# Sample compression of a four-layer decoder: float32 products taken as three float32r products of upper and lower parts, a scratch copy of the residual stream in DRAM, and another placing of the five value buffers

## The chip, the cores and the metric

One core of a Trainium2 chip runs the whole program. The metric is device time in microseconds (us) of one execution; the median of several executions is compared. Engines are named as in the profile: PE (TensorE matmul), PEld (its weight load), DVE (VectorE), ACT (ScalarE), POOL (GpSimd), SP (SyncE, which here only issues DMAs). A name with q (SPq, ACTq) is the engine's instruction queue, where DMA issues and waits are recorded.

## The reference, cut to what matters

Four layers, each a token mixer and a SwiGLU block. Layers 0 and 3 use native sparse attention. For each of 8 samples with 2048 cached tokens (16 pages of 128), the cached rows are first compressed:

```python
def compress(rows, pe, w1, w2, k_gain):          # rows: 2048 cached tokens, 2 slots, 4 kv heads, 64
    seg = rows.reshape(B, n_seg, CMP_STRIDE, 2, N_KV_HEADS, HEAD_DIM)      # segments of 16 tokens
    w1r = w1.reshape(2, CMP_RATIO, CMP_STRIDE, HEAD_DIM, CMP_HIDDEN)       # CMP_RATIO 2, CMP_HIDDEN 128
    part = jnp.einsum('bnlsgd,srldf->bnrsgf', seg, w1r)
    hid = jnp.einsum('sld,sldf->sf', pe, w1)[:, None, :]
    for r in range(CMP_RATIO):
        hid = hid + part[:, r:r + n_cmp, r]
    out = jnp.einsum('bcsgf,sfd->bcsgd', jax.nn.silu(hid), w2)
    return rmsnorm(out[:, :, 0], k_gain), out[:, :, 1]
```

The query of each sample then attends to the compressed rows, to the 16 best blocks of 64 cached tokens, and to a window of 512 tokens; the three outputs are gated, projected, and added to the residual stream.

## The kernel before

Everything is in float32. A plan runs one stage after the other, with a barrier of all engines between the blocks of a stage. An attention stage has these blocks: projection, heads, compression and attention of the prompt (`nsa_attend_causal` is its last), then `nsa_sample_scores` and `nsa_sample_attend` for the samples, then `nsa_out`. `core.xT` (the residual stream, 128 partitions x 4160 floats) and `core.hT` (a scratch of the same size) live in SBUF through the whole program.

**Scores block.** For each sample b of 8, all 16 pages lie in one of two buffers `pages[b % 2]` (6.3 MB); each page has 512 floats per partition of rows to compress and 256 floats of selection keys. A sample has four units n = 4b + q, one for each pair (slot s, pair of kv heads gp). A unit is 16 float32 matmuls with 256 moving columns (L2515) that add up in one PSUM bank `bh[n % 2]`; each is recorded as two MATMUL instructions, so a unit is 32 of them. The moving operand is read from the page in runs of 8 floats. ACT takes the bank through Silu into `hid` (L2566), which frees the bank for unit n + 2. After units 0, 1 and 2 of sample b PE does the second product, the transposition and the small score product of sample b - 1 (`compress`, `turn`, `score`, L2472 to L2499), which ACT and DVE serve with the normalisation between them. After unit 3, 16 matmuls (L2526) multiply the sample's queries with the selection keys.

SP issues the page loads in the order of the samples, one DMA per page (L2405). The loads of sample b + 1 wait until PE has finished sample b - 1, whose buffer they take. ACT issues the second half of the first sample's pages before its own work. Behind its last page SP issues the values of sample 0 into `core.hT`.

**Attend block.** POOL issues the window keys of all samples (`wk`, 8 DMAs). PE needs them for the window scores (L2728, signal `win`); the maximum, the exponentials and the transposition of the weights follow (signal `nm` when the maxima are there); then PE multiplies the weights with the values, sample after sample (L2734). The values (16 pages of 128 KB and one window load `wV` of 512 KB a sample) go through NVS = 5 buffers: `core.hT`, the room of `w1`, two of their own, and a part of `wk` that is free after `win`. SP issues samples 1 and 2 whole and the first half of samples 3 to 7; ACT, when its exponentials are done, issues the second halves of 3 to 7. The selection of blocks uses two tiles of 1089 floats, `gt` and `eq`, on DVE.

The split of a float32 operand into an upper part (an ACT copy that rounds to float32r) and a lower part (a DVE subtraction of it) is already used for the other weights of the program: `SplitWeights`, L231 and L236, with three matmuls (lower times upper, upper times lower, upper times upper) in L252 and L1676.

Of the kernel before, what the change touches and what calls it, by code (L numbers as in the profile page):

```python
# [2161 lines left out]
def nsa_attend_causal(core, proj, qrT, kT, pc, vc, oT):  # L2162
# [8 lines left out]
    in_ = core.sig("nat_in")  # L2171
# [26 lines left out]
    with ExitStack() as inner:  # L2198
# [183 lines left out]
    for n, c in total.items():  # L2382
        sg[n].close(c)
    core.end_stage()
# [26 lines left out]
def nsa_sample_scores(core, j, w1, w2, bias, g0, qblk, qz, Sc, vcs, prob, new_k, new_v, local, V0, wV0):  # L2411
# [6 lines left out]
    names = ("h", "h_done", "sc", "sc_done", "o", "v_done", "sq", "ss", "rt", "kn", "t", "t_done", "c", "c_done", "qz")  # L2418
# [4 lines left out]
    with ExitStack() as inner:  # L2423
        sb, ps = tiles(core, inner)
        pt = local.pt
        pages = [sb(f"pages{u}", [P, NPAGE, PGC + 2 * P]) for u in range(2)]
# [9 lines left out]
        def at(n, c):  # L2436
            return sg[n].sem, sg[n].at(c)

# [5 lines left out]
        def _(sync):  # L2444
# [9 lines left out]
            sync.dma_start(wV0[:], io["cache_wv"][j, 0]).then_inc(v0_in.sem, 16)  # L2454
# [16 lines left out]
        def _(pe):  # L2471
# [28 lines left out]

            for b in range(NB):
                u = b % 2
                pe.wait_ge(pg_in[u].sem, pg_in[u].at(16 * NPAGE * (b // 2 + 1)))
                for q in range(4):
# [6 lines left out]
                    o = bh[n % 2][:, 0:2 * (NSEG_S + 1)].rearrange("p (g c) -> p g c", g=2)  # L2511
                    x = pages[u][:, :, 0:PGC].rearrange("p pg (s g l n) -> p s g l pg n", s=2, g=NG, l=8)
# [7 lines left out]
                    if b and q < 3:  # L2520
                        (compress, turn, score)[q](b - 1)
# [12 lines left out]
        def _(act):  # L2534
# [22 lines left out]
            load_pages(act, 0, NPAGE // 2, NPAGE)  # L2557
            for b in range(NB):
                for q in range(4):
# [3 lines left out]
                    if q == 0 and b >= 2:  # L2563

                        act.wait_ge(*at("o", b - 1))
                    act.activation(hid[b % 2][:, s, 2 * gp:2 * gp + 2, :],  # L2566
                                   bh[n % 2][:, 0:2 * (NSEG_S + 1)].rearrange("p (g c) -> p g c", g=2)[:, :, 1:NSEG_S],
                                   ACT.Silu, bias=bias[:, s:s + 1]).then_inc(sg["h_done"].sem, 1)
                    if b and q < 3:
# [639 lines left out]
```

## Time and profile before

| | us |
|---|---|
| median of 3 runs | 4487.06 |
| lowest, highest | 4482.43, 4487.84 |
| the profiled execution, its time | 4486.98 |
| its span in the trace | 4485.2 |
| PE busy | 3813.6 (85%) |
| ACT busy, DVE busy | 1213.3 (27%), 1647.1 (37%) |

The profile has a table of busy times, 40 slices of the span with the TensorE clock granted in each, the DMA queues, and groups of instructions by line. The trace behind it gives each engine's instructions in order of time (the timeline), where a group's second number is the time it takes and the bracket says how long the engine was idle before and what ended that. The scores block of layer 0 runs from 468.9 to 769.7 us, its attend block to 874.96 us; those of layer 3 lie at 3616 to 4029 us with the same pattern.

### The profile page before, as it was taken

The page shows a single profiled execution, that of the slowest core. Times are in us where ns is not written, and L with a number is a line of the kernel's source. Part 1 is how long each engine was busy: PE and PEld are TensorE (multiplying, and loading weights), DVE is VectorE, ACT ScalarE, POOL GpSimd, SP SyncE. Part 2 cuts the span into 40 slices and gives each one's busy share as a digit, 9 for nine tenths or more (in the row PEclk, how much of TensorE's full clock was granted, in tenths as well). Part 3 has the DMA queues.
Part 4 walks back from the last instruction along what each step waited for, and adds up shares of the span by engine and source line. Part 5 has one row for each costly group of instructions (what it writes and reads, how often), then busy time and mean ns, then how long its engine had stood idle before and what let it go on. Part 6 is the DMA issues. An engine that isn't in the chain of part 4 may idle for free. (4 is left out here: it accounts for less than half of the span.)

```text
span 4485.2 us, 83639 instructions
## 1 busy us (share of the span) xinstructions
PE 3813.6 (85%) x34068; PEld 3376.8 (75%) x34068; DVE 1647.1 (37%) x2490; ACT 1213.3 (27%) x1999; POOL 925.2 (21%) x740
## 2 busy tenths in 40 slices
PE   8579798599989945987999887999867979949999
PEld 7464586499988725877999847999856457739999
DVE  3558101233331165434332584332354810023332
ACT  3236111133210221222331243331333611212321
POOL 0514100033310003312331002331042420003330
PEclk9769899699999957987999988999976989969999
DMA  4200454522222110011222301222320045462222
GB/s 144 99 13 1 172 196 155 186 80 92 95 85 68 58 42 24 4 54 57 92 92 97 81 24 62 89 97 90 104 112 20 1 172 170 147 206 83 90 99 83
DMA packets 173515, 407.88 MB, mean 91 GB/s; under 512 B 38194, under 2 KB 90453, under 8 KB 172125
## 3 DMA queue, kind: packets, MB, share of 16 engines
q1 hardware_dynamic: 154788, 375.65, 24.8%
q10 hardware_dynamic: 13824, 16.78, 1.2%
q0 software_dynamic: 4672, 12.18, 0.8%
q8 instruction: 170, 2.79, 0.3%
q14 instruction: 61, 0.49, 0.0%
HBM read 387.89 MB, written 33.39 MB: 94 GB/s over the span
## 5 line engine op out<-in xcount | busy, mean ns | idle before, releaser
L252 PE MATMUL acc<-h_hi,ffn_w_lo 128*128 128x260 f32 x2816 | 798.2, 283 | 23.7 <-DVE ffn_w_lo L236 23.7
L252 PE MATMUL acc<-h_lo,ffn_w_hi 128*128 128x260 f32 x2816 | 801.0, 284 | 0.0
L252 PE MATMUL acc<-h_hi,ffn_w_hi 128*128 128x260 f32 x2816 | 797.5, 283 | 0.0
L252 PEld LDWEIGHTS acc<-h_hi,ffn_w_lo 128*128 128x128 f32 x2816 | 534.9, 190 | 26.2 <-DVE ffn_w_lo L236 26.2
L231 ACT ACTIVATE ffn_w_hi<-ffn_w_raw 128x1024 fp32r<-128x1024 f32 (+1 forms) x240 | 275.1, 1146 | 1032.2 <-PE acc L252 1032.1
L252 PEld LDWEIGHTS acc<-h_hi,ffn_w_hi 128*128 128x128 f32 x2816 | 533.7, 190 | 0.0
L252 PEld LDWEIGHTS acc<-h_lo,ffn_w_hi 128*128 128x128 f32 x2816 | 532.1, 189 | 0.0
L2515 PE MATMUL bh<-pages,cmp_w 128*128 128x256 f32 x2048 | 459.1, 383 | 47.8 <-DMA pages<-in_cache_kT 47.8
L236 DVE TENSOR_TENSOR ffn_w_lo<-ffn_w_raw,ffn_w_hi 128x1024 fp32r<-128x1024 f32 (+1 forms) x240 | 347.6, 1448 | 408.3 <-ACT ffn_w_hi L231 408.3
L2515 PEld LDWEIGHTS bh<-pages,cmp_w 128*128 128x128 f32 x2048 | 387.4, 191 | 111.4 <-DMA pages<-in_cache_kT 48.7
L252 PE MATMUL acc<-gu_lo,ffn_w_hi 128*128 128x260 f32 x1408 | 398.6, 283 | 0.0
L252 PE MATMUL acc<-gu_hi,ffn_w_hi 128*128 128x260 f32 x1408 | 397.7, 282 | 0.0
L252 PE MATMUL acc<-gu_hi,ffn_w_lo 128*128 128x260 f32 x1408 | 397.1, 282 | 0.0
L252 PEld LDWEIGHTS acc<-gu_hi,ffn_w_lo 128*128 128x128 f32 x1408 | 265.0, 188 | 0.0
L252 PEld LDWEIGHTS acc<-gu_hi,ffn_w_hi 128*128 128x128 f32 x1408 | 264.8, 188 | 0.0
L252 PEld LDWEIGHTS acc<-gu_lo,ffn_w_hi 128*128 128x128 f32 x1408 | 264.6, 188 | 0.0
L408 POOL TENSOR_TENSOR silu<-silu,std 128x520 f32<-128x520 f32 x88 | 141.5, 1608 | 428.0 <-ACT silu L341 428.0
L2588 DVE TENSOR_REDUCE ss<-sq 127x4 f32<-127x256 f32 x16 | 6.7, 420 | 545.9 <-ACT sq L2539 545.9
L413 POOL TENSOR_TENSOR gu_lo<-full,gu_hi 128x520 f32 x88 | 185.3, 2106 | 14.7 <-POOL gu_hi L411 14.7
L461 PE MATMUL acc<-mixed,w 128*128 128x260 f32 x768 | 170.1, 385 | 20.2 <-DVE mixed L882 20.2
L2322 POOL TENSOR_TENSOR pr<-pr,coef 128x512 f32<-128x512 f32 (+3 forms) x64 | 148.5, 2320 | 181.1 <-DVE coef L2338 181.1
L461 PEld LDWEIGHTS acc<-mixed,w 128*128 128x128 f32 x768 | 146.9, 191 | 43.6 <-issue 20.8
(482 smaller groups left out, 6861.7 us busy)
## 6 DMA issues: line engine op xcount, KB each, us to landing
pages<-in_cache_kT SPq DMA_DIRECT2D x240, 384.0 KB, 3.8
ffn_w_raw<-in_w_gu SPq DMA_DIRECT2D x176, 512.0 KB, 3.6
ffn_w_raw<-in_w_down SPq DMA_DIRECT2D x64, 704.0 KB, 3.9
out_win_sample<-in_cache_win SPq DMA_DIRECT2D x2, 8176.0 KB
w<-in_rwkv_rkv SPq DMA_DIRECT2D x24, 512.0 KB, 3.2
conv_w_raw<-in_conv_w SPq DMA_DIRECT2D x24, 512.0 KB, 3.3
oT<-in_nsa_w_in SPq DMA_DIRECT2D x8, 1304.0 KB, 6.1
nsa_w_raw<-in_nsa_w_in SPq DMA_DIRECT2D x8, 1304.0 KB, 6.1
```

The lines of the kernel that those rows point to most:

```text
L231: act.activation(self.hi[u][:, 0:kn, 0:width], self.raw[u][:, 0:kn, 0:width], ACT.Copy).then_inc(self.hi_ready.sem, 1)
L236: eng.tensor_tensor(self.lo[u][:, 0:kn, 0:width], self.raw[u][:, 0:kn, 0:width], self.hi[u][:, 0:kn, 0:width].bitcast(F32), ALU.subtract). ...
L252: mm = pe.matmul(out[:, a, 0:HALF], w[u][:, k, :], h[:, k0 + k, cols], start=(first and k == 0 and i == 0), stop=(last and k == kn - 1 and ...
L408: pool.tensor_tensor(silu[u][:, :], silu[u][:, :], std[:, :], ALU.mult).then_inc(silu_scaled.sem, 1)
L413: pool.tensor_tensor(lo, full[u][:, :], hi.bitcast(F32), ALU.subtract).then_inc(gu_done.sem, 1)
L461: mm = pe.matmul(acc[u][:, a, 0:HALF], slots[u][:, k, :], src[:, k, a * HALF:(a + 1) * HALF], start=(k == 0), stop=(k == K - 1))
L2322: pool.tensor_tensor(x, x, coef[u % 2][:, :].rearrange("p (h o) -> p h o", o=1) .broadcast_to([P, HG, P * (t + 1)]), ALU.mult).then_inc(sg ...
L2515: mm = pe.matmul(o[:, :, 1 - r:1 - r + NSEG_S].rearrange("p g (pg n) -> p g pg n", n=8), w1[:, s, i, :], x[:, s, 2 * gp:2 * gp + 2, lp], s ...
L2588: dve.tensor_reduce(ss[:], sq[:], AXX, ALU.add).then_inc(sg["ss"].sem, 1)
```

## The change

1. **Scores block: three float32r products.** ACT copies `w1` (4096 floats per partition) into `w1_hi`, which lies in `core.hT`; DVE subtracts into `w1_lo`. For each unit ACT copies the unit's 16 x 128 floats of the pages in two halves into a `ring` of two places, which lies in `core.xT` (`upper`), and DVE subtracts that copy from the page in place (`lower`). PE then runs 48 matmuls of 256 columns instead of 16 float32 ones. ACT and DVE work two units ahead of PE.
2. **Other layout of the pages and the PSUM bank.** The host stores even and odd segments apart. The moving operand now has runs of 4 floats; the bank has 384 columns. Odd compressed rows come out of its middle part; even ones are the sum of two parts, which DVE forms in two instructions (`evens`) before ACT's second Silu.
3. `turn` and `score` of sample b - 1 move behind units 2 and 3.
4. **The residual stream goes to DRAM.** SP writes `core.xT` to `s_x` in the block of the prompt's attention; POOL reads it back in the attend block after `nm`. Between, its room holds the ring, and then `gt` and `eq`.
5. **Value buffers.** Still five: two in the room of the first page buffer, `core.hT`, the room of `w1`, and the part of `wk`. The values of sample 0 now wait until sample 6 of the scores block is finished. Sample 3 is issued whole by POOL behind the window keys; SP issues 1 and 2 whole and half of 4 to 7, ACT the other halves of 4 to 7.

```diff
@@ nsa_attend_causal, sync
+            sync.dma_start(io["s_x"], core.xT[:]).then_inc(spilled.sem, 16)
+            sync.wait_ge(spilled.sem, spilled.at(16))
@@ nsa_sample_scores, sync
-            sync.dma_start(wV0[:], io["cache_wv"][j, 0]).then_inc(v0_in.sem, 16)
+            sync.wait_ge(*at("sc", NB - 1))
+            sync.dma_start(wV0, io["cache_wv"][j, 0]).then_inc(v0_in.sem, 16)
@@ nsa_sample_scores, tensor
+            pe.wait_ge(*at("w_low", 1))
...
+                    x_lo = pages_lo[u][:, :, 128 * q:128 * q + 128].rearrange("p pg (l x n) -> p l x pg n", l=8, x=4)
+                    x_hi = ring[n % 2].rearrange("p pg (l x n) -> p l x pg n", l=8, x=4)
+                    pe.wait_ge(*at("low", 2 * n + 2))
                     for i in range(CMP_LP):
                         r, lp = i // 8, i % 8
-                        mm = pe.matmul(o[:, :, 1 - r:1 - r + NSEG_S].rearrange("p g (pg n) -> p g pg n", n=8),
-                                       w1[:, s, i, :], x[:, s, 2 * gp:2 * gp + 2, lp], start=(i == 0),
-                                       stop=(i == CMP_LP - 1), skip_group_check=True)
+                        for m, (w, x) in enumerate(((w1_lo, x_hi), (w1_hi, x_lo), (w1_hi, x_hi))):
+                            mm = pe.matmul(bh[n % 2][:, 128 * (1 - r):128 * (1 - r) + 256]
+                                           .rearrange("p (x pg n) -> p x pg n", x=4, pg=NPAGE),
+                                           w[:, s, i, :], x[:, lp], start=(i == 0 and m == 0),
+                                           stop=(i == CMP_LP - 1 and m == 2), skip_group_check=True)
@@ nsa_sample_scores, scalar
+            act.activation(w1_hi, w1[:], ACT.Copy).then_inc(sg["w_up"].sem, 1)
+            def upper(n):
+                b, u = n // 4, n // 4 % 2
+                if n % 4 == 0:
+                    act.wait_ge(pg_in[u].sem, pg_in[u].at(16 * NPAGE * (b // 2 + 1)))
+                if n >= 2:
+                    act.wait_ge(*at("h", n - 1))
+                for half in range(2):
+                    pg, cols = part(n, half)
+                    act.activation(ring[n % 2][:, pg, :], pages[u][:, pg, cols], ACT.Copy).then_inc(sg["up"].sem, 1)
@@ nsa_sample_scores, scalar, for each unit n, after the wait for "h"
+                    if n + 2 < 4 * NB:
+                        upper(n + 2)
+                    act.wait_ge(*at("even", n + 1))
+                    act.activation(out[:, :, 0:NC_S:2], bh[n % 2][:, 128:256].rearrange("p (g m) -> p g m", g=2), ACT.Silu,
+                                   bias=bias[:, s:s + 1])
+                    act.activation(out[:, :, 1:NC_S:2], even[n % 2][:], ACT.Silu, bias=bias[:, s:s + 1]
+                                   ).then_inc(sg["h_done"].sem, 1)
@@ nsa_sample_scores, vector
+            for n in range(4 * NB + 2):
+                if n >= 2:
+                    if n >= 4:
+                        dve.wait_ge(*at("h_done", n - 3))
+                    evens(n - 2)
+                if n < 4 * NB:
+                    lower(n)
+                if n % 4 == 2 and 4 < n < 4 * NB:
+                    norm(n // 4 - 1)
@@ nsa_sample_attend, sync
-            for b in range(1, NB):
+            for b in (*range(1, NVS - 2), *range(NVS - 1, NB)):
...
-                load_values(sync, b, 0, NPAGE if b < 3 else NPAGE // 2)
+                load_values(sync, b, 0, NPAGE if b < NVS - 1 else NPAGE // 2)
@@ nsa_sample_attend, gpsimd, behind the window keys
+            b = NVS - 2
+            pool.dma_start(wV[b], io["cache_wv"][j, b]).then_inc(v_in[b].sem, 16)
+            load_values(pool, b, 0, NPAGE)
+            pool.wait_ge(*at("nm"))
+            pool.dma_start(core.xT[:], io["s_x"]).then_inc(x_back.sem, 16)
+            pool.wait_ge(x_back.sem, x_back.at(16))
@@ nsa_sample_attend, scalar
-            for b in range(3, NB):
+            for b in range(NVS - 1, NB):
```

PE's order in the scores block of layer 0 before, from the end of sample 0 into sample 1 (bh: the two banks; bs: scores with the selection keys; bo: second product of the sample before; x16: sixteen float32 matmuls, one unit):

```order
L2526 MATMUL bs<-pages_108,qz 32x512 x16
L2515 MATMUL bh_116<-pages_109,cmp_w_10 128x2x128 x16
L2480 MATMUL bo<-cmp_w_11,hid_110 127x64 x8
L2515 MATMUL bh_117<-pages_109,cmp_w_10 128x2x128 x16
L2489 MATMUL btc<-ident,kn 128x127 x2
```

The same place now, around the end of the first unit of sample 1 (x_upper: the ring; h_upper: `w1_hi`; cmp_w_lo: `w1_lo`):

```order
L2540 MATMUL bh_126<-x_upper,cmp_w_lo 128x256
L2540 MATMUL bh_126<-pages_lo,h_upper 128x256
L2540 MATMUL bh_126<-x_upper,h_upper 128x256
L2502 MATMUL bo<-cmp_w_13,hid_120 127x64 x8
L2540 MATMUL bh_127<-x_upper,cmp_w_lo 128x256
```

Three matmuls stand where one stood, 16 times in a unit; the second product keeps its place behind the first unit.

ACT's order in the same stretch before, from the first Silu of sample 1 on:

```order
L2566 ACTIVATE hid_111<-bh_116,cmp_bias 128x254
L2539 ACTIVATE sq<-bo 127x256
L2541 ACTIVATE vcs<-bo 127x256
L2543 ACT_TABLE_LOAD
L2543 ACTIVATE ss<-ss,cols 127x4
L2566 ACT_TABLE_LOAD
L2566 ACTIVATE hid_111<-bh_117,cmp_bias 128x254
```

ACT's order there now (x_upper<-pages: the two upper halves of the unit after next):

```order
L2594 ACTIVATE x_upper<-pages_117 128x1024 x2
L2610 ACTIVATE hid_121<-bh_126,cmp_bias 128x2x64
L2612 ACTIVATE hid_121<-even_118,cmp_bias 128x2x63
L2565 ACTIVATE sq<-bo 127x256
L2567 ACTIVATE vcs<-bo 127x256
L2569 ACT_TABLE_LOAD
L2569 ACTIVATE ss<-ss,cols 127x4
L2594 ACTIVATE x_upper<-pages_117 128x1024 x2
L2610 ACT_TABLE_LOAD
L2610 ACTIVATE hid_121<-bh_127,cmp_bias 128x2x64
```

Two copies stand ahead of each pair of Silus, and the load of Silu's table now comes behind copies that wait for PE.

POOL's order at the start of the attend block of layer 0 before (before: a mask for the selection; wk: window keys; the rows behind are the next block's):

```order
L2678 DMA before<-in_c_before 128x1089
L2680 DMA wk<-in_cache_wkT 128x1024 x8
L2622 UNCONDITIONAL_BRANCH
L2911 UNCONDITIONAL_BRANCH
L187 TENSOR_TENSOR hT<-xT 128x520
```

POOL's order there now, up to the first of sample 3's pages (pt: the page table; cmp_w: the room of `w1`, the fourth value buffer):

```order
L2752 DMA before<-in_c_before 128x1089
L2754 DMA wk<-in_cache_wkT 128x1024 x8
L2756 DMA pages<-in_cache_wv 128x1024
L2405 UNCONDITIONAL_BRANCH
L2405 ISA
L2407 TENSOR_LOAD pt
L2407 ISA x2
L2408 ISA
L2408 DMA cmp_w_12<-in_cache_v 128x256
```

Sample 3's values stand behind the window keys on POOL, out of SP's and ACT's queues.

## Rows read from the trace of the kernel before

**Rows 1.** Page, costliest groups: line, engine, out<-in, shape, xcount | busy us, mean ns

```profile
L2515 PE MATMUL bh<-pages,cmp_w 128*128 128x256 f32 x2048 | 459.1, 383 | 47.8 <-DMA pages<-in_cache_kT 47.8
```

**Rows 2.** Timeline of PE, layer 0, one whole sample: start us, us, what

```profile
555.02 3.64 PE L2526 MATMUL bs<-pages,qz 128*32 128x512 f32 x32
558.59 7.17 PE L2515 MATMUL bh<-pages,cmp_w 128*128 128x256 f32 x32
565.60 1.88 PE L2480 MATMUL bo<-cmp_w,hid 128*127 128x64 f32 x16
567.32 7.13 PE L2515 MATMUL bh<-pages,cmp_w 128*128 128x256 f32 x32
574.28 0.38 PE L2489 MATMUL btc<-ident,kn 127*128 127x127 f32 x2
574.50 7.07 PE L2515 MATMUL bh<-pages,cmp_w 128*128 128x256 f32 x32
581.41 0.51 PE L2498 MATMUL btc<-qblk,kcT 128*127 128x8 f32 x4
581.77 7.15 PE L2515 MATMUL bh<-pages,cmp_w 128*128 128x256 f32 x32
588.85 3.64 PE L2526 MATMUL bs<-pages,qz 128*32 128x512 f32 x32
```

**Rows 3.** Busy times of one stretch of L252 (260 columns): us, PE busy (x), ..., PEclk

```profile
1000.00:1240.00 240.00, 240.00 (x2006) 240.00 (x2006) 83.08 (x77) 72.39 (x71) 80.44 (x57) 1.00 0.27 93
```

**Rows 4.** Timeline of PE, the projection's products with 326 columns, 20 starts apart

```profile
33.01 0.31 PE L1676 MATMUL bank<-nsa_w_lo,h_hi 128*128 128x326 f32 x1
...
35.99 0.31 PE L1676 MATMUL bank<-nsa_w_hi,h_hi 128*128 128x326 f32 x1
```

**Rows 5.** Line L231 and line L236: ns min/median/max, first and last start, forms

```profile
L231 ACT ACTIVATE nso_w_hi<-nso_w_raw x16: 1040/1059/1061, 880.7 to 4073.9; 128x1024 fp32r<-128x1024 f32 x16
L236 DVE TENSOR_TENSOR nso_w_lo<-nso_w_raw,nso_w_hi x16: 1216/1224/1226, 881.9 to 4075.0; 128x1024 fp32r<-128x1024 f32 x16
```

**Rows 6.** Timeline of ACT, layer 0, the work behind a sample's first unit

```profile
565.80 0.47 ACT L2566 ACTIVATE hid<-bh,cmp_bias 128x254 f32<-128x254 f32 x1 [10.20 <-PE bh L2515]
567.52 0.38 ACT L2539 ACTIVATE sq<-bo 127x256 f32<-127x256 f32 x1 [1.25 <-PE bo L2480]
...
568.19 1.28 ACT L2543 ACT_TABLE_LOAD   x1
```

**Rows 7.** Timelines of ACT's queue and PE at the block's start, layer 0

```profile
471.22 8.92 ACTq L2405 DMA_DIRECT2D pages<-in_cache_kT  x8
...
491.86 29.39 PE L2515 MATMUL bh<-pages,cmp_w 128*128 128x256 f32 x128 [23.71 <-DMA pages<-in_cache_kT]
```

**Rows 8.** Timeline of SP's queue, the page loads of one sample

```profile
559.73 1.57 SPq L2405 DMA_DIRECT2D pages<-in_cache_kT  x2
...
562.17 17.10 SPq L2405 DMA_DIRECT2D pages<-in_cache_kT  x14
```

**Rows 9.** Busy times by stretch; the last two columns are DMA share and GB/s

```profile
579.00:583.00 4.00, 4.00 (x22) 3.56 (x22) 0.00 (x0) 0.55 (x2) 0.00 (x0) 1.00 0.67 229
583.00:587.00 4.00, 4.00 (x20) 3.54 (x19) 0.00 (x0) 0.00 (x0) 0.00 (x0) 1.00 0.00 0
```

**Rows 10.** Timelines of SP's queue in the attend block, layer 0, samples 3 and 7

```profile
812.31 0.35 SPq L2672 DMA_DIRECT2D wV<-in_cache_wv  x1
...
823.09 0.36 SPq L2672 DMA_DIRECT2D wk<-in_cache_wv  x1
...
857.97 9.71 SPq L2405 DMA_DIRECT2D V<-in_cache_v  x8
```

**Rows 11.** Timeline of PE in the attend block, layer 0, the last sample

```profile
869.52 3.64 PE L2734 MATMUL bank<-V,wk 128*32 128x64 f32 x128 [6.54 <-DMA V<-in_cache_v]
```

**Rows 12.** Busy times by stretch: prompt attention, then the loads of the attend block

```profile
300.00:470.00 170.00, 163.86 (x1007) 79.85 (x1006) 132.54 (x370) 99.31 (x292) 74.45 (x33) 0.97 0.00 1
...
820.00:840.00 20.00, 7.24 (x273) 6.82 (x269) 1.13 (x4) 0.00 (x0) 0.00 (x0) 0.59 0.80 249
```

More of the change, by code:

```diff
@@ L2425, in nsa_sample_scores @@
         pt = local.pt
-        pages = [sb(f"pages{u}", [P, NPAGE, PGC + 2 * P]) for u in range(2)]
+        with ExitStack() as once:
+            pages1_lo = tiles(core, once)[0]("pages1_lo", [P, NPAGE, PGC + 2 * P], F32R)
+        pages, pages_lo = [pages0, sb("pages1", [P, NPAGE, PGC + 2 * P])], [pages0_lo, pages1_lo]
+        w1_hi = core.h_upper[:, 0:2 * CMP_LP * P].rearrange("p (s i n) -> p s i n", s=2, i=CMP_LP)
+        even = [sb(f"even{u}", [P, 2, NSEG_S // 2 - 1]) for u in range(2)]
+        ring = [core.x_upper[:, 2048 * u:2048 * (u + 1)].rearrange("p (k n) -> p k n", k=NPAGE) for u in range(2)]
         hid = [sb(f"hid{u}", [P, 2, NG, NC_S]) for u in range(2)]
@@ L2437, in at, with part @@
             return sg[n].sem, sg[n].at(c)
+        def part(n, half):
+            return slice(NPAGE // 2 * half, NPAGE // 2 * (half + 1)), slice(128 * (n % 4), 128 * (n % 4) + 128)
         def load_pages(eng, b, first, end):
@@ L2565, in _ @@
                         act.wait_ge(*at("o", b - 1))
[L2566 to L2569, printed above, removed]
-                        (compress, turn, score)[q](b - 1)
+                    out = hid[b % 2][:, s, 2 * gp:2 * gp + 2, :]
+                    if n + 2 < 4 * NB:
[5 more added lines that the diff above has]
+                                   ).then_inc(sg["h_done"].sem, 1)
+                    if b and q != 1:
+                        (compress, None, turn, score)[q](b - 1)
             act.wait_ge(*at("sc", NB))
@@ L2585, in _, with lower, norm @@
             ins.then_inc(sg["qz"].sem, 1)
-            for b in range(NB):
+            dve.wait_ge(*at("w_up", 1))
+            dve.tensor_tensor(w1_lo[:], w1[:], w1_hi.bitcast(F32), ALU.subtract).then_inc(sg["w_low"].sem, 1)
+            def lower(n):
+                u = n // 4 % 2
+                for half in range(2):
+                    pg, cols = part(n, half)
+                    dve.wait_ge(*at("up", 2 * n + half + 1))
+                    dve.tensor_tensor(pages_lo[u][:, pg, cols], pages[u][:, pg, cols], ring[n % 2][:, pg, :].bitcast(F32),
+                                      ALU.subtract).then_inc(sg["low"].sem, 1)
+            def norm(b):
                 dve.wait_ge(*at("sq", b + 1))
@@ L2597, in _, with evens @@
                                   .broadcast_to([NC_S, NG, HD]), ALU.mult).then_inc(sg["kn"].sem, 1)
+            def evens(n):
+                a, c = (bh[n % 2][:, 256 * i:256 * i + 128].rearrange("p (g m) -> p g m", g=2) for i in range(2))
+                dve.wait_ge(*at("h", n + 1))
+                chain.link(dve.tensor_copy(even[n % 2][:], c[:, :, 0:NSEG_S // 2 - 1]))
+                dve.tensor_tensor(even[n % 2][:], even[n % 2][:], a[:, :, 1:NSEG_S // 2], ALU.add).then_inc(sg["even"].sem, 1)
+            for n in range(4 * NB + 2):
[7 more added lines that the diff above has]
+                    norm(n // 4 - 1)
+            norm(NB - 1)
             chain.close()
@@ L2623, in nsa_sample_attend @@
         sb, ps = tiles(core, inner)
[L2624 to L2625 removed]
+        V, wV = list(V), list(wV)
         wk = sb("wk", [P, NB, 2, NWT * P])
@@ L2927, in nsa_stage @@
         sb, _ps = tiles(core, stage)
+        with ExitStack() as once:
+            sbo, _ps = tiles(core, once)
+            sbo("before_w1", [P, KC * SEQ + P])
+            w1_lo = sbo("cmp_w1_lo", [P, 2, CMP_LP, P], F32R)
         oT, o = sb("oT", [P, KC, SEQ]), sb("o", [P, P])
@@ L2973, in sb @@
         return ctx.enter_context(nc.sbuf_tensor(name, shape, dt))
+    with ExitStack() as once:
+        core.x_upper, core.h_upper = (once.enter_context(nc.sbuf_tensor(n, [P, KC * T], F32R)) for n in ("x_upper", "h_upper"))
     core.xT = sb("xT", [P, KC, T])
```

50 lines of the change are left out of this document (30 added, 20 removed).

## The prediction, made before the changed kernel was run

> **What bounds the kernel now.** I first read the page's costliest groups. The line that the change rewrites, L2515, keeps PE busy for 459.1 us in both attention layers [rows 1], against 4485.2 us of span. Then I read PE's timeline through one sample of the scores block. PE never waits there: a sample runs from 555.02 to 588.85, 33.83 us, and each row starts when the one before ends [rows 2]. Inside it the selection scores take 3.57 us (555.02 to 558.59), the second product 1.72 (565.60 to 567.32), the transposition 0.22 and the small score 0.36; these 5.87 us stay. The four units share the other 27.96, so a unit of 32 instructions takes 6.99: 0.216 us an instruction by the 6.91 us of the third unit (574.50 to 581.41), and about 0.09 where units meet. So the scores block is bound by PE's streaming of columns. ACT works there for a few instructions a sample [rows 6], DVE for less. The attend block is bound elsewhere: PE idles before each sample's values, 6.54 us before the last one [rows 11], and SP's queue shows why: it issues page after page without a gap until 867.68 (857.97 + 9.71) [rows 10].
>
> **A unit now: 48 matmuls instead of 32 instructions.** Nothing in the trace shows a three-part product with 256 columns; two rows lie next to it. With 260 columns, 2006 matmuls fill 240 us, 0.1196 us each, at a granted clock of 1.00, which is 2.4 GHz [rows 3]. With 326 columns 20 of them take 2.98 us, 0.149 each [rows 4]. The line through both gives 0.118 at 256. A unit is then 48 x 0.118 + 0.09 = 5.75 us, 1.24 less. A sample has four: 4.96 less, and a sample takes 28.87. Over 8 samples a layer gains 39.7 us.
>
> For this product the bounds are: below, half of the float32 instruction, 0.108 us, if that instruction passes each column twice [rows 2]; above, 0.216, if reading runs of 4 floats goes no faster than a float32 instruction. I take 0.118, since both of its rows are the same form of product with the same weight loads; their moving operand lies in one piece, though, which the new one does not.
>
> A rule bears on this gap. The Trainium skill (SBUF — State Buffer, section "Door 1: The DMA port swizzle") says that engine reads go by lines of 16 bytes and run at full rate if a line is hit at least twice in a row. A run of 4 floats is one such line. By that rule the runs cost nothing and the sum stays as it is; no row here shows a float32r operand in such runs. Another rule speaks for a lower price: the Trainium skill (TensorE: Matmul & The Clock Gate, section "Wait — 56ns, not 53.3ns?") gives columns divided by 2.4 GHz plus 2.5 ns between starts. For 260 columns it would be 0.111 us and the row shows 0.1196, so the row decides against it; by it a unit would take 5.33 us.
>
> **ACT's and DVE's new work: hidden.** Per unit ACT adds two copies of 1024 elements at 1.06 us and DVE two subtractions at 1.22 [rows 5]. The Silu of 0.47 us becomes two, no dearer than 0.47 each [rows 6]; DVE's two small instructions for the even rows cost at most as much. ACT then has about 3.1 us and DVE about 3.4 in a unit of 5.75. The busiest place is the unit behind the second product: two copies 2.1, two Silus 0.9, two evacuations (0.38 each with overlap) 0.7, two table loads of 1.28, a root of about 0.3: 6.6 us [rows 5, 6] against 5.75 + 1.72 = 7.47 between PE's signals. Now the chain: when PE ends unit n, ACT copies for unit n + 2, the first half ready after 1.06, and DVE needs two subtractions more: 1.06 + 2.44 = 3.5 us. PE has unit n + 1 to do, 5.75. The bank of n + 1's successor is freed by the Silus at about 2.1 + 0.9 = 3.0, or 4.3 with a table load ahead of them. Behind a normalisation DVE comes some 2 us later. None of it reaches 5.75. If the cover were gone, each microsecond missing in the busiest unit would cost 14 us, as there are 7 such units in each of two layers.
>
> **The first unit of each layer: +3.5 us.** PE starts when the first sample's pages are in, at 491.86 [rows 7]. Now 3.5 us of splitting come behind that landing. The split of the weights is hidden: ACT's issues end at 480.14 (471.22 + 8.92), 4096 elements take four times 1.06, DVE's part four times 1.22, which ends near 489.3, before the pages land [rows 5, 7].
>
> **Page loads: nearly a bound.** The load of the next sample starts when a sample ends. In the trace the release is at 558.59 and the last of 16 issues at about 578.9 (562.17 + 17.10 - 0.35) [rows 2, 8]; between 579 and 583 the DMA engines are at 0.67, and idle from 583 on, so the pages are in by about 582.6 [rows 9], 24.0 us after the release. Splitting adds 3.5: 27.5 us. A sample's period on PE is 28.87. There is cover of 1.4 us, where there was 33.83 - 24.0 = 9.8 before. ACT will sit in its wait for pages some 5 us a sample, with the Silu of the third unit queued behind; that Silu comes at about 24.0 + 2.1 + 0.9 = 27.0, again before 28.87. SP's order within the block is unchanged up to the values of sample 0, which now start about 29 us before the block's last scores and need some 22.
>
> **The residual stream: 0.** SP's write of 2.1 MB falls in the prompt attention, where the DMA engines stand at a share of 0.00 over 170 us [rows 12]; its wait holds only SP, which has nothing else there. The read comes behind `nm`, when the window scores are done, on POOL. Beside it the value loads keep the engines at 0.80 with 249 GB/s [rows 12]; at some 300 GB/s the read is 7 us of all engines, and 0.20 of the 56 us from SP's issue for sample 3 to its last one (812 to 868) [rows 10] is 11 us. It fits with little to spare. Nobody but POOL waits for it before the next block.
>
> **The attend block: -10.8 us a layer.** SP's last issue sets the end: values of sample 7 end at 867.68 and PE starts on them at 869.52 [rows 10, 11]. Taking sample 3 off SP removes 812.31 to 823.09, 10.78 us [rows 10]. ACT loses the same half. Sample 3 goes to POOL behind the window keys, in the same queue, so it can't pass them; 17 issues at SP's pace (8 in 9.26 to 9.71 us) [rows 10] would end near 800, and even three times as slow near 835, when PE still has 4 samples of about 4.5 us [rows 11] to do before 859. The bounds are 0 (contention gives the gain back) and -10.8; I take the latter, for the loads are bound by issues one after another.
>
> **The sum**, against the profiled execution's 4486.98 us, which is 0.1 below the median: per layer -39.7 + 3.5 - 10.8 = -47.0, for two layers -94.0. 4486.98 - 94.0 = 4393.
>
> **Rivals.**
>
> Runs of 4 floats halve the read rate. Each matmul takes 0.216 us. A unit is 48 x 0.216 + 0.09 = 10.5, 3.5 more than now, for 64 units +222; with +7 and -21.6 the time is 4486.98 + 208 = 4695, slower. For it speaks that no float32r product of the trace has such runs; against it, that runs of 8 floats cost a float32 instruction nothing visible. The kernel is slower from 0.1485 us a matmul on: (6.99 + 0.23 - 0.09) / 48, where 0.23 is the other terms' 14.6 us over 64 units.
>
> The page loads bind. If splitting conversions or fetches push landing and split from 27.5 to 30.5, samples 2 to 7 of each layer wait 1.6 us: 12 x 1.6 = +20, 4413. Against it: the queue is as before and nothing new loads in this stretch.
>
> The attend block gains nothing, because the read of the stream and POOL's issues take what SP saves: 4393 + 21.6 = 4415. Against it speaks the free fifth of the DMA engines [rows 12].
>
> The matmul takes 0.108 us, half of a float32 instruction. A unit is 5.27, a sample 26.95, but landing and split hold it at 27.5, -6.3 against 33.83: per layer about -51 + 3.5 - 10.8, in all 4370. Against it speaks the row with 260 columns [rows 3].
>
> The conversions bind: ACT's copies out of pages, in pieces of 128 floats, take half as long again, and the busiest unit then needs 7.7 against 7.47 and delays what follows: 14 x about 1 us, 4407.
>
> **Chances.** The forecast 0.67, runs halve the rate 0.07, page loads 0.09, no gain in the attend block 0.08, the faster matmul 0.05, conversions 0.04. A measurement of this kernel can tell 0.2%, 9 us, from no change. Only the first rival is slower: 0.07; a matmul near its breaking point gives 0.01 for no change; faster 0.92. The range goes from the faster matmul, 4370, to the dearest of the small losses, 4415, with a little for two at once: 4420. Beyond it lies mainly the halved rate.
>
> **What would show it.** In the profile after: 0.118 us between starts in the rewritten line; 28.9 us a sample; PE idle for pages or for DVE's lower parts only before each layer's first unit, near 27 us; SP's last value issue 10.8 us earlier against the block's start; the ACT wait for pages of about 5 us with PE unaffected. The prediction is wrong if the starts are further apart, or if PE waits for the lower parts at the first unit of samples 2 to 7.

## The result and the profile after

| | before, us | after, us |
|---|---|---|
| median | 4488.53 (12 runs) | 4472.68 (12 runs) |
| lowest, highest | 4482.43, 4500.33 | 4463.32, 4480.52 |
| span of the profiled execution | 4485.2 | 4471.8 |

The ratio is 0.9963 (0.9953 to 0.9973): 15.9 us faster. The prediction, 4393 with a range from 4370 to 4420, is wrong: the sign is right, but of the 94 us of gain some 16 came.

First the costliest groups of the page after. They answer to [rows 1]; three groups of 1024 matmuls stand where one of 2048 instructions stood.

```profile
L2540 PE MATMUL bh<-x_upper,cmp_w_lo 128*128 128x256 f32 x1024 | 323.3, 316 | 55.2 <-DVE pages_lo L2639 55.2
L2540 PE MATMUL bh<-pages_lo,h_upper 128*128 128x256 f32 x1024 | 318.8, 311 | 0.0
L2540 PE MATMUL bh<-x_upper,h_upper 128*128 128x256 f32 x1024 | 318.3, 311 | 0.0
```

The idle time in front is that of each layer's first unit only, 55.2 us for both, against 47.8 in [rows 1]. PE never waits for the lower parts elsewhere. But the durations overlap, so the busy time doesn't tell the price. That is told by PE's timeline of layer 0 after: start, us, what. It answers to [rows 2] inside a unit.

```profile
569.76 0.31 PE L2540 MATMUL bh<-x_upper,cmp_w_lo 128*128 128x256 f32 x1
...
570.90 0.31 PE L2540 MATMUL bh<-x_upper,h_upper 128*128 128x256 f32 x1
```

Nine starts lie in this stretch, eight intervals in 1.14 us: 0.143 us a matmul, where 0.118 was forecast. A unit is then 48 x 0.143 + 0.09 = 6.95, and it was 6.99. The starts of the selection scores (L2552) lie 33.61 to 33.66 us apart, and lay 33.83 apart before: 0.2 us gained a sample instead of 4.96.

Does the new work of ACT, DVE or the DMA engines slow PE down? Here are three stretches of the kernel after. The columns are those of [rows 9]: the stretch, its length, the busy time and count of PE, PEld, DVE, ACT and POOL, the granted clock, the DMA share and GB/s.

```profile
541.00:547.00 6.00, 6.00 (x44) 6.00 (x43) 2.95 (x4) 4.10 (x5) 0.00 (x0) 1.00 0.87 275
583.00:589.00 6.00, 6.00 (x44) 6.00 (x43) 2.88 (x4) 2.99 (x5) 0.00 (x0) 1.00 0.12 47
573.40:575.90 2.50, 2.50 (x19) 2.50 (x18) 0.00 (x0) 0.00 (x0) 0.00 (x0) 1.00 0.86 271
```

The first two hold 44 matmuls each, with the DMA engines at 0.87 or 0.12. In the third DVE, ACT and POOL do nothing at all, and the starts from 573.33 to 575.91 are 18 intervals of 0.143 us, as elsewhere. The granted clock is 1.00 in all three, the 2.4 GHz level. So neither the clock nor DMA traffic nor the other engines' work explains the price.

The start of the block answers to [rows 7], the wait for pages to the forecast of some 5 us. First ACT's timeline after, then PE's first start.

```profile
551.35 2.17 ACT L2594 ACTIVATE x_upper<-pages 128x1024 fp32r<-128x1024 f32 x2 [4.80 <-DMA pages<-in_cache_kT]
```

```profile
493.40 0.55 PE L2540 MATMUL bh<-x_upper,cmp_w_lo 128*128 128x256 f32 x1 [27.37 <-DVE pages_lo L2639]
```

PE idles 27.37 us in place of 23.71, 3.66 more; the forecast was 3.5 more. ACT's 4.80 us for pages delay nobody in this kernel.

The attend block answers to [rows 10] and [rows 11]. SP's queue after, its first issue, sample 2, 4 and 7:

```profile
769.85 0.36 SPq L2746 DMA_DIRECT2D pages<-in_cache_wv  x1
...
793.34 19.59 SPq L2408 DMA_DIRECT2D hT<-in_cache_v  x16
813.15 0.36 SPq L2746 DMA_DIRECT2D wk<-in_cache_wv  x1
...
849.24 9.20 SPq L2408 DMA_DIRECT2D hT<-in_cache_v  x8
```

PE's last sample after:

```profile
860.27 3.72 PE L2814 MATMUL bank<-hT,wk 128*32 128x64 f32 x128 [6.38 <-DMA hT<-in_cache_v]
```

Behind sample 2 SP goes straight to sample 4. It ends at 858.44 instead of 867.68, 9.2 us earlier. Two lines of ACT bound the block in layer 0, first before, then after:

```profile
769.74 1.28 ACT L2685 ACT_TABLE_LOAD   x1 [0.27 <-PEq L2423]
...
875.33 0.28 ACT L2710 ACTIVATE o<-bank 128x128 f32<-128x128 f32 x1 [67.31 <-PE bank L2765]
```

```profile
769.86 1.28 ACT L2765 ACT_TABLE_LOAD   x1 [0.27 <-PEq L2435]
...
865.94 0.28 ACT L2790 ACTIVATE o<-bank 128x128 f32<-128x128 f32 x1 [60.12 <-PE bank L2845]
```

From start to start the block takes 96.08 us in layer 0 (before 105.59) and 98.75 in layer 3 (before 110.26): 21.0 us less for both, where 21.6 were forecast. POOL's timeline after shows sample 3's last page and the stream's way back:

```profile
797.23 0.54 POOL L2408 DMA_DIRECT2D cmp_w<-in_cache_v  x1 [0.75 <-issue]
800.24 0.53 POOL L2759 DMA_DIRECT2D xT<-s_x  x1 [2.47 <-DVE small L2886]
```

The scores blocks (468.91 to 769.7 before, 466.79 to 769.86 after; layer 3, 302.2 and 302.9) are 2.3 and 0.7 us longer. So the attend blocks bring 21 us and the scores blocks take back 3. The two profiled spans differ by 13.4, so some 5 are lost elsewhere. From layer 0's last output copy to layer 3's scores block it takes 2741.8 us before and 2748.6 after, while layer 0's scores block starts 2.1 us earlier. Apart from SP's write of the stream the code there is unchanged, and the last two versions of the experiments, whose code there is the same, differ by as much (2746.0 and 2752.9). So these 5 us are not put down to the change.

### The profile page after: what moved, and what is told of

Read it like the earlier page. It is cut to its first block and busy times, and to the rows that moved or that the text cites. A ratio compares the mean times of both kernels' runs of the same rounds, so it can differ in the third digit from the quotient of the medians.

```text
span 4471.8 us, 86340 instructions
## 1 busy us (share of the span) xinstructions
PE 3812.6 (85%) x35092; PEld 3434.8 (77%) x35092; DVE 1843.7 (41%) x2748; ACT 1360.5 (30%) x2193; POOL 944.4 (21%) x777
## 5 line engine op out<-in xcount | busy, mean ns | idle before, releaser
L252 PE MATMUL acc<-h_hi,ffn_w_lo 128*128 128x260 f32 x2816 | 798.7, 284 | 22.8 <-DVE ffn_w_lo L236 22.8
L252 PE MATMUL acc<-h_lo,ffn_w_hi 128*128 128x260 f32 x2816 | 801.5, 285 | 0.0
L252 PE MATMUL acc<-h_hi,ffn_w_hi 128*128 128x260 f32 x2816 | 798.0, 283 | 0.0
L231 ACT ACTIVATE ffn_w_hi<-ffn_w_raw 128x1024 fp32r<-128x1024 f32 (+1 forms) x240 | 275.1, 1146 | 1032.7 <-PE acc L252 1032.7
L252 PEld LDWEIGHTS acc<-h_hi,ffn_w_lo 128*128 128x128 f32 x2816 | 535.4, 190 | 25.4 <-DVE ffn_w_lo L236 25.4
L252 PEld LDWEIGHTS acc<-h_hi,ffn_w_hi 128*128 128x128 f32 x2816 | 534.2, 190 | 0.0
L252 PEld LDWEIGHTS acc<-h_lo,ffn_w_hi 128*128 128x128 f32 x2816 | 532.6, 189 | 0.0
L236 DVE TENSOR_TENSOR ffn_w_lo<-ffn_w_raw,ffn_w_hi 128x1024 fp32r<-128x1024 f32 (+1 forms) x240 | 347.7, 1449 | 408.1 <-ACT ffn_w_hi L231 408.1
L252 PE MATMUL acc<-gu_lo,ffn_w_hi 128*128 128x260 f32 x1408 | 398.6, 283 | 0.0
L252 PE MATMUL acc<-gu_hi,ffn_w_hi 128*128 128x260 f32 x1408 | 397.7, 282 | 0.0
L252 PE MATMUL acc<-gu_hi,ffn_w_lo 128*128 128x260 f32 x1408 | 397.2, 282 | 0.0
L2540 PE MATMUL bh<-x_upper,cmp_w_lo 128*128 128x256 f32 x1024 | 323.3, 316 | 55.2 <-DVE pages_lo L2639 55.2
L2540 PE MATMUL bh<-pages_lo,h_upper 128*128 128x256 f32 x1024 | 318.8, 311 | 0.0
L2540 PE MATMUL bh<-x_upper,h_upper 128*128 128x256 f32 x1024 | 318.3, 311 | 0.0
L252 PEld LDWEIGHTS acc<-gu_hi,ffn_w_lo 128*128 128x128 f32 x1408 | 265.0, 188 | 0.0
L252 PEld LDWEIGHTS acc<-gu_hi,ffn_w_hi 128*128 128x128 f32 x1408 | 264.8, 188 | 0.0
L252 PEld LDWEIGHTS acc<-gu_lo,ffn_w_hi 128*128 128x128 f32 x1408 | 264.6, 188 | 0.0
L2540 PEld LDWEIGHTS bh<-x_upper,cmp_w_lo 128*128 128x128 f32 x1024 | 199.3, 195 | 67.8 <-issue 67.8
L2594 ACT ACTIVATE x_upper<-pages 128x1024 fp32r<-128x1024 f32 x128 | 133.8, 1096 | 308.4 <-PE bh L2540 231.2
L2540 PEld LDWEIGHTS bh<-x_upper,h_upper 128*128 128x128 f32 x1024 | 200.1, 195 | 0.0
L2540 PEld LDWEIGHTS bh<-pages_lo,h_upper 128*128 128x128 f32 x1024 | 199.8, 195 | 0.0
```

What stands on the lines that cost most here:

```text
L231: act.activation(self.hi[u][:, 0:kn, 0:width], self.raw[u][:, 0:kn, 0:width], ACT.Copy).then_inc(self.hi_ready.sem, 1)
L236: eng.tensor_tensor(self.lo[u][:, 0:kn, 0:width], self.raw[u][:, 0:kn, 0:width], self.hi[u][:, 0:kn, 0:width].bitcast(F32), ALU.subtract). ...
L252: mm = pe.matmul(out[:, a, 0:HALF], w[u][:, k, :], h[:, k0 + k, cols], start=(first and k == 0 and i == 0), stop=(last and k == kn - 1 and ...
L2540: mm = pe.matmul(bh[n % 2][:, 128 * (1 - r):128 * (1 - r) + 256] .rearrange("p (x pg n) -> p x pg n", x=4, pg=NPAGE), w[:, s, i, :], x[:, ...
L2594: act.activation(ring[n % 2][:, pg, :], pages[u][:, pg, cols], ACT.Copy).then_inc(sg["up"].sem, 1)
```

## The experiments

Two questions: what makes the matmul cost 0.143 us, and what would have been late next at 0.118. The theory: the price lies in the length of the runs in which PE reads its moving operand, 4 floats. The expectations call it theory 1, and theory A in the run with 8 floats. Its rivals are named there.

**Runs of 128 and of 16 floats read.** The time alone counts: the order of the hidden columns is changed, so other terms are summed; the matmuls are the same in number and size. The edit for 128, and the same for 16 with `"p pg (l c) -> p l pg c"`; `x_hi` and the view of the PSUM bank are changed to match, and the 256 columns are written to PSUM in one piece in each of these kernels:

```diff
-x_lo = pages_lo[u][:, :, 128 * q:128 * q + 128].rearrange("p pg (l x n) -> p l x pg n", l=8, x=4)
+x_lo = pages_lo[u][:, :, 128 * q:128 * q + 128].rearrange("p (l k) c -> p l k c", l=8)
```

> The changed kernel, but each matmul of the rewritten line reads its 256 columns as two runs of 128 floats (two whole pages' part of the unit) instead of 64 runs of 4; the same floats are read over a unit, in another order, so this part of the computation is changed (the columns of the hidden rows are mixed) and only the time is of interest. Theory 1, the runs: the start of each run costs, and in long runs a matmul starts every 0.118 us as with 260 columns in one piece, instead of 0.143; a unit takes 5.75 us, a sample about 28.9, and the kernel about 64 x 1.2 = 75 us less than the changed one, near 4396. Theory 2, the code: these matmuls stand one after another in straight code, not in a hardware loop, and 0.143 us is the pace at which such code comes; nothing changes, 0.143 and 4472. Theory 3, ACT and DVE working on the same tiles hold PE's reads up: nothing changes either.

> As the kernel with runs of 128, but 16 runs of 16 floats a matmul; the columns of the hidden rows are in another order, only the time is of interest. Theory 1 with a fixed price per run: the 64 runs of 4 cost 0.143 - 0.118 = 0.025 us, 0.4 ns each, so 16 runs give 0.124 us between starts. Theory 1 with a threshold (a run of 8 or more is free): 0.118. Theories 2 and 3: 0.143.

Runs of 128: 4456.39 us (4453.76 to 4457.32), ratio 0.9939 (0.9922 to 0.9955). Runs of 16: 4448.98 in one execution. The same stretch as above, of the kernel with runs of 128:

```profile
541.00:547.00 6.00, 6.00 (x53) 6.00 (x52) 2.18 (x4) 2.11 (x4) 0.00 (x0) 1.00 0.96 312
```

and of the kernel with runs of 16:

```profile
541.00:547.00 6.00, 6.00 (x52) 6.00 (x51) 0.57 (x2) 0.42 (x1) 0.00 (x0) 1.00 0.72 245
```

52 or 53 matmuls where 44 stood, while their number, their size and the work of ACT and DVE are as before. So the pace of straight code and the other engines' accesses, theories 2 and 3, are out. The last sample of layer 0 waits for nothing in either kernel; the first line is that with runs of 128, the second that with 16:

```profile
715.79:744.72 28.93, 28.93 (x248) 26.27 (x247) 10.78 (x20) 11.48 (x21) 0.00 (x0) 1.00 0.30 92
```

```profile
708.08:737.45 29.37, 29.37 (x248) 26.72 (x247) 10.78 (x20) 11.49 (x21) 0.00 (x0) 1.00 0.31 91
```

28.93 us is within 0.1 of the forecast 28.87. From a sample's second unit to its third, with no small product between them, it is 5.79 us with runs of 128 and 5.90 with 16. Less the 0.09 where units meet this is 0.119 and 0.121 us a matmul. The 0.121 lies between the two forms of the theory (0.124 with a fixed price per run, 0.118 with a threshold). Yet the samples before it take 31.0 to 33.2 us in layer 0 and up to 35.4 in layer 3, so the time near 4396 that was expected didn't come. PE's timeline with runs of 128 shows why, and ACT's beside it:

```profile
585.50 0.61 PE L2520 MATMUL btc<-qblk,kcT 128*127 128x8 f32 x4 [1.93 <-ACT kcT L2574]
```

```profile
582.62 2.01 ACT L2594 ACTIVATE x_upper<-pages 128x1024 fp32r<-128x1024 f32 x2 [6.60 <-DMA pages<-in_cache_kT]
584.54 0.36 ACT L2610 ACTIVATE hid<-bh,cmp_bias 128x128 f32<-128x128 f32 x1
584.79 0.40 ACT L2612 ACTIVATE hid<-even,cmp_bias 128x126 f32<-128x126 f32 x1
585.08 0.37 ACT L2574 ACTIVATE kcT<-btc 128x254 f32<-128x254 f32 x1
```

The `kcT` copy, which PE's small score product needs, stands in ACT's queue behind the next sample's first upper halves, and these wait for its pages. PE had done the transposition (`turn`) at 577.5. PE waits 14.0 us for `kcT` in layer 0 and 21.4 in layer 3.

A wait can cost more than its own length. The same product one sample earlier, at 552.69, came after 2.00 us of waiting, and just behind it the granted clock is 0.50, the 1.2 GHz level:

```profile
554.00:556.00 2.00, 2.00 (x16) 0.50 (x12) 2.00 (x2) 1.14 (x4) 0.00 (x0) 0.50 0.04 8
```

The sample from 553.22 to 586.04 takes 32.82 us: 28.93 as above, 1.93 for its own wait at 585.50, and 2.0 more for the stretch at the lower clock. Not every wait is followed by one (none follows that of 585.50). In all, the fourteen periods between samples are 52 us longer than 14 x 28.93. The waits account for 34.5 of that, the stretches at 1.2 GHz for most of the rest.

**Runs of 2 floats** (the same kind of edit, `"p pg (l z c) -> p l z pg c"` with z=8, and the same remark on what is summed):

> As before, but 128 runs of 2 floats a matmul; the columns are in another order, only the time is of interest. Theory 1 with a fixed price per run: 0.118 + 128 x 0.4 ns = 0.168 us between starts, a unit of 8.2 us, the kernel near 4472 + 64 x 1.2 = 4550. Theories 2 and 3: 0.143 and 4472.

4855.0 us in one execution. PE's timeline:

```profile
574.25 0.45 PE L2540 MATMUL bh<-pages_lo,h_upper 128*128 128x256 f32 x1
574.52 0.45 PE L2540 MATMUL bh<-x_upper,h_upper 128*128 128x256 f32 x1
574.78 0.45 PE L2540 MATMUL bh<-x_upper,cmp_w_lo 128*128 128x256 f32 x1
575.05 0.45 PE L2540 MATMUL bh<-pages_lo,h_upper 128*128 128x256 f32 x1
```

0.267 us apart, not the 0.168 of a fixed price per run, and 4855 us, not 4550. Runs half as long cost 1.87 times as much. The price follows the length of the runs, and theories 2 and 3 (0.143) fall here too, but a fixed price per run is wrong as well.

**Runs of 8 floats** (z=2), to tell a price that hides below 0.120 us from one that is added at every size:

> The changed kernel with the moving operand of the score matmuls read in 32 runs of 8 floats instead of 64 runs of 4 (which changes the order of the hidden columns, and so what is summed; the time alone is of interest). Each run costs about 2.1 ns (0.265 us at 128 runs, 0.143 at 64). Theory A: that price and the 0.120 us of the engine run beside each other and the longer one counts, so 32 runs (0.07 us) are hidden: matmuls start 0.120 us apart, sample periods 31 to 33 us as with runs of 16, time near 4450. Rival: the runs add a bit at every size, on the line between 16 runs (0.120) and 64 (0.143): 0.128 us apart, unit 0.5 us longer, periods about 32 to 33.5 and a time near 4462.

4453.31 us in one execution. The stretch again:

```profile
541.00:547.00 6.00, 6.00 (x46) 6.00 (x46) 3.11 (x5) 3.31 (x4) 0.00 (x0) 1.00 0.91 297
```

From 541.10 to 546.87 there are 43 intervals, 0.134 us each, with single ones from 0.12 to 0.15; over whole units of 6.45 us it is 0.133. Both expectations of the price fall: theory A's 0.120 and the line's 0.128. The time near 4450 came all the same, but not for theory A's reason: the matmuls are slower, and in exchange PE waits for `kcT` only in layer 3, 5.1 us. The sample periods, 31.6 to 31.8 in layer 0, are those of a PE-bound block (5.87 + 4 x 6.45 = 31.7). What the runs give together, each taken from a sample's second unit to its third (5.79, 5.90, 6.45, 6.95 and 12.93 us), less 0.09, by 48:

| floats in a run | runs | us between starts | from |
|---|---|---|---|
| 128 | 2 | 0.119 | runs of 128 |
| 16 | 16 | 0.121 | runs of 16 |
| 8 | 32 | 0.133 | runs of 8 |
| 4 | 64 | 0.143 | the kernel after |
| 2 | 128 | 0.267 | runs of 2 |

It is no straight line, and no maximum of two either: from 16 to 8 floats it rises by 0.012, from 8 to 4 by 0.010, from 4 to 2 by 0.124. The distance from one run to the next is not what counts: it is 128 floats in the ring and 768 in the pages, and in the kernel after the matmuls of both start 0.14 us apart. The reads in runs of 8, 4 and 2 also have one more nested level in their view than those of 16 and 128; no run tells how much of the step from 16 to 8 is due to that. What in the chip makes this form is open.

**Reads of 16 floats, with PSUM written in runs of 4 instead**, so that the columns stand where the kernel after puts them.

```diff
-x_hi = ring[n % 2].rearrange("p pg (l x n) -> p l x pg n", l=8, x=4)
+x_hi = ring[n % 2].rearrange("p pg (l x n) -> p l pg x n", l=8, x=4)
...
-    .rearrange("p (x pg n) -> p x pg n", x=4, pg=NPAGE),
+    .rearrange("p (x pg n) -> p pg x n", x=4, pg=NPAGE),
```

> The changed kernel with the matmuls reading runs of 16 floats and writing the PSUM bank in runs of 4 floats, so that each result lands where it belongs. If only the reads cost (theory 1), 0.118 to 0.124 us between starts, and the kernel takes about 4400 to 4420. If PSUM writes in short runs cost as much as reads do, 0.143 or more and nothing is won, 4472 or above. Theory 2: 0.143.

4451.17 us (4448.89 to 4459.06), ratio 0.9929 (0.9912 to 0.9945). The starts are 0.121 apart (574.08 to 575.17 are nine intervals), and the last sample of layer 0 takes 29.37 us, as with runs of 16 written in one piece. So short runs cost PE something when it reads them from SBUF, and nothing that can be seen when it writes them to PSUM in pieces of 4. The time, expected at 4400 to 4420, is missed, for the wait for `kcT` is there too, 10.5 and 20.7 us in the two layers:

```profile
584.57 0.61 PE L2520 MATMUL btc<-qblk,kcT 128*127 128x8 f32 x4 [1.39 <-ACT kcT L2574]
```

**The transposition and the small score product (`turn` and `score`) one unit earlier**, as in the kernel before, so that the `kcT` copy stands ahead of the wait for pages in ACT's queue. Once on top of the last kernel, once on the kernel after alone:

```diff
-                    if b and q != 1:
-                        (compress, None, turn, score)[q](b - 1)
+                    if b and q < 3:
+                        (compress, turn, score)[q](b - 1)
```

> The kernel that reads runs of 16 and writes PSUM in runs of 4, with the transposition and the small score product of the sample before put back behind units 1 and 2, as in the kernel before. Theory A: in that kernel PE waits in each sample for ACT's copy of the transposed keys (kcT), because the copy is queued on ACT behind the wait for the next sample's pages; put back, the copy stands ahead of that wait. Then a period is page landing plus splitting, 27.5 to 29 us where the loads take 24 to 25.5 us, and about 3 us less than with psum4 in every sample from the second to the seventh: 12 x 3 = 36 us less, near 4415. Theory B: the period is set by the rate of the page loads alone, and kcT's wait only takes the place of another; then nothing changes, 4451.

> The changed kernel with only that move: transposition and small score product behind units 1 and 2 again, reads in runs of 4. PE does not wait for kcT in the changed kernel (a sample lasts 33.6 us, the pages are in 5 us before PE needs them), so theory A expects no change, 33.6 us a sample and about 4472; if the two steps' place mattered by itself, the period would differ.

With both edits: 4407.35 us (4403.01 to 4409.77), ratio 0.9810 (0.9794 to 0.9827), so 84 us faster than the 4491.60 of before beside it, and faster than the kernel after too. ACT's timeline there shows the same wait for pages, but behind it only the small copy `Sc`, which PE doesn't wait for:

```profile
577.00 2.01 ACT L2594 ACTIVATE x_upper<-pages 128x1024 fp32r<-128x1024 f32 x2 [6.30 <-DMA pages<-in_cache_kT]
578.92 0.37 ACT L2610 ACTIVATE hid<-bh,cmp_bias 128x128 f32<-128x128 f32 x1
579.18 0.40 ACT L2612 ACTIVATE hid<-even,cmp_bias 128x126 f32<-128x126 f32 x1
579.46 0.17 ACT L2579 ACTIVATE Sc<-btc 127x16 f32<-127x16 f32 x1
```

Samples take 29.5 us in layer 0 and 29.5 to 29.9 in layer 3, and between samples no wait for `kcT` is left. In layer 3 the next bound shows: at the first unit of three samples PE waits for the lower parts, 1.0 us in all, for instance

```profile
3696.55 0.35 PE L2540 MATMUL bh<-x_upper,cmp_w_lo 128*128 128x256 f32 x1 [0.40 <-DVE pages_lo L2639]
```

On the kernel after alone the move brings nothing that one execution can show: 4480.81 us and samples of 33.7. At 0.143 us a matmul PE comes for `kcT` late enough. The longer runs alone bring a part of the gain (4451.17 against 4472.68); the move pays only on top of them.

**Sample 3's values on POOL, alone in the kernel before.**

```diff
-            for b in range(1, NB):
+            for b in (*range(1, NVS - 2), *range(NVS - 1, NB)):
...
+            b = NVS - 2
+            pool.dma_start(wV[b][:], io["cache_wv"][j, b]).then_inc(v_in[b].sem, 16)
+            load_values(pool, b, 0, NPAGE)
```

Not shown here: ACT's loop over the second halves starts at `NVS - 1` instead of 3, so that neither SP nor ACT issues anything of sample 3.

> The kernel before with one part of the change alone: the values of sample 3 are issued by POOL behind the window keys, SP and ACT go on with sample 4; the scores block is untouched and the residual stream stays in SBUF. If SP's row of issues sets the attend block's end, it ends 10.8 us earlier in each layer: -21.6, ratio near 0.9952. If the gain in the changed kernel came from the other buffers or from elsewhere, no change.

4469.32 us (4462.48 to 4473.65), ratio 0.9948 (0.9931 to 0.9966). The attend blocks take 94.66 and 99.35 us, 21.8 less than before, and samples of the scores block still 33.83. SP's last issue and PE's last sample:

```profile
848.20 9.88 SPq L2405 DMA_DIRECT2D V<-in_cache_v  x8
```

```profile
859.82 3.64 PE L2737 MATMUL bank<-V,wk 128*32 128x64 f32 x128 [5.99 <-DMA V<-in_cache_v]
```

This one edit gives as much as the whole change: 0.9948 beside 0.9963, with intervals that overlap.

**The stream isn't read back** (POOL fills `xT` with ones, so the layers behind compute on other data):

```diff
-            pool.dma_start(core.xT[:], io["s_x"]).then_inc(x_back.sem, 16)
+            pool.memset(core.xT[:], 1.0).then_inc(x_back.sem, 16)
```

> The changed kernel without the read of the residual stream from DRAM: POOL fills core.xT with ones instead, so this part of the computation is left out and what follows works on other numbers. If the read is hidden, the attend block of layer 0 takes 96 us as in the changed kernel (769.9 to 865.9) and that of layer 3 98.8. If the read holds the value loads up, both are shorter, by up to 7 us, which is what 2.1 MB take at 300 GB/s.

4474.04 us in one execution; the attend blocks take 96.97 and 98.10, against 96.08 and 98.75 with the read. It costs nothing that can be seen, though the DMA engines stand at 0.94 between 800 and 808 with it and at 0.44 without.

**The first sample's pages ahead of the second's**, on the fastest version:

```diff
+                if b == 1:
+                    sync.wait_ge(pg_in[0].sem, pg_in[0].at(16 * NPAGE))
                 load_pages(sync, b, 0, NPAGE // 2 if b == 0 else NPAGE)
```

> The version with PSUM written in runs of 4 and the score block one unit later (4407.35 us), with one edit more: in each layer SyncE issues sample 1's page loads only when all of sample 0's pages have landed. In the profile sample 0's pages share the DMA engines with sample 1's and the first matmul waits until about 493.4. Theory: alone they land some 4 us sooner, so TensorE's first start in each layer is some 4 us earlier, sample 1's pages still come in time, and the time is some 8 us less, near 4399. Rival: sample 1's pages come late by what is gained, the second sample starts late on the wait for its pages, and the time stays at 4407 or above (up to 4415).

4410.33 us (4405.69 to 4418.99), ratio 0.9818 (0.9802 to 0.9835): no gain. From ACT's first page issue to its first copy out of the pages it takes 20.8 us with the wait (469.03 to 489.84) and 20.4 without it (469.74 to 490.18); in layer 3 it takes 21.1 in both. So the pages land no earlier, and not 4 us. From 476 to 488 the DMA engines move 357 to 394 GB/s in both, and the 6.2 to 6.4 MB moved by 488 are about the first sample's 6.3: they hardly served the second sample's loads before the first's. PE's start is bound by the transfer itself. The rival's late second sample didn't come either (29.5 us). One sample of layer 3 takes 33.28 us, since PE waits at its first unit for the lower parts:

```profile
3822.82 0.47 PE L2542 MATMUL bh<-x_upper,cmp_w_lo 128*128 128x256 f32 x1 [2.28 <-DVE pages_lo L2641]
```

Behind that wait, from 3823.0 to 3826.3, the granted clock is 0.50 again.

## Why the prediction was wrong

- **A unit of 48 matmuls: wrong.** The step that failed is the price of 0.118 us a matmul, taken from [rows 3] and [rows 4], whose operands lie in one piece. It measured 0.143, so a unit takes 6.95 instead of 5.75. Over 64 units that is 77 us, nearly all of the 78 that are missing between the medians. The prediction named this difference of form and passed over it, with 0.118 taken and 0.216 as the upper end; the range of the time stopped at 4420 all the same, where 0.143 gives about 4470. With runs of 128 the price is 0.119 and a sample without a wait takes 28.93, so the two rows were right for the form that they show; with runs of 16 it is 0.121.
- By the Trainium skill (SBUF — State Buffer, section "Door 1: The DMA port swizzle") runs of 4 floats, a line of 16 bytes each, would be read at full rate. Here they go at 0.143 us where long runs go at 0.119, and runs of 8 at 0.133; only at 2 floats does the price double. The measurement decides.
- **The rival of the halved read rate** named the right cause and had its size wrong: 0.216 was its price, and the break-even of 0.1485 us lay just above what was measured. The gain of the scores block was nearly used up, not reversed.
- **ACT's and DVE's work hidden: right in this kernel, incomplete for the time forecast.** Copies took 1.10 us (1.06 forecast), DVE's subtractions 1.23 (1.22 forecast). But the prediction looked only at the Silu behind ACT's wait for pages and not at the `kcT` copy behind it. At 0.119 to 0.121 us a matmul PE waited 10 to 21 us a layer for that copy, and ran at the lower clock behind some of the waits. So even with the price as forecast the time would have been about 4455, not 4393: a second miss, which the first one hid. The runs with the move of `turn` and `score` show it.
- **First unit:** 3.66 us more in layer 0, 3.5 forecast. Right.
- **Page loads nearly a bound:** right. With samples of 33.6 us PE never met it. At 29.5 it did, barely: no such wait in layer 0, 1.0 us over layer 3, and 2.28 us before one sample of the last version. ACT waited about 4.8 us a sample for the pages in the kernel after, where some 5 were forecast.
- **The stream:** right, as the run without the read shows. Its write lay beside the prompt's attention and nothing waited for it.
- **The attend block:** 21.0 us of 21.6, as 9.5 and 11.5 by layer; against the block's start SP's last issue ends 9.4 and 11.0 us earlier, where 10.8 was forecast. Right, and shown to come from POOL taking sample 3, which alone brings 21.8.
- **The forecast as a whole** comes near the version with both edits: 4393, plus 16 samples x (29.50 - 28.87) = 10 us for a matmul of 0.121 and its edges, is 4403; 4407.35 was measured, with the kernel before at 4491.60 beside it instead of the sum's 4486.98. That is a different kernel from the one that was forecast, and the sum was made to fit afterwards.

## What to carry to other kernels

Before a float32 product is turned into three float32r products, look at the runs in which the moving operand is read. At 16 floats the new form keeps its gain here (a unit of 5.90 us against 6.99), at 8 it keeps half (6.45), at 4 next to nothing (6.95). The float32 form was only seen with runs of 8. If the layout leaves a choice, read long and write PSUM in the short pieces. And when an engine gets a wait, go through everything queued behind it, to the end of the period, and ask what each item's reader does once the bottleneck is faster: the item that was harmless at one speed was the bound at the next.

## What the runs showed of the hardware

- The read price of these three-part products is no straight line: 0.119, 0.121, 0.133, 0.143 and 0.267 us for 256 columns in runs of 128, 16, 8, 4 and 2 floats.
- A wait of PE of 2 to 5 us was in some cases followed by a stretch at the 1.2 GHz level, and then cost some 2 to 3 us on top of its length.
- While PE reads short runs, ACT's copies in the same stretch are slower too: their mean is 1096 ns with runs of 4 and 1093 with runs of 2, and 1052 to 1055 with runs of 8, 16 and 128. The page's rows, of the kernel after and of that with runs of 16:

```profile
L2594 ACT ACTIVATE x_upper<-pages 128x1024 fp32r<-128x1024 f32 x128 | 133.8, 1096 | 308.4 <-PE bh L2540 231.2
```

```profile
L2594 ACT ACTIVATE x_upper<-pages 128x1024 fp32r<-128x1024 f32 x128 | 128.4, 1053 | 297.5 <-PE bh L2540 193.1
```

- Only PE's way of reading differs between these kernels, so it is what slows the copies, directly or through PE's pace. DVE's subtractions stay at 1221 to 1226 ns in all of them. Why ACT and not DVE is slower is not shown.
- POOL issues a page of 128 KB every 1.3 us, and SP one every 1.2 to 1.3 beside it. The third engine takes its share of the issues without slowing SP.
